# Moving 16 groups of V gathers from the tail to the steps beside the products

### What is the reference?

```python
def peer_ffn(xn, w_q, sub_keys, u, v):
    def block(xb):                                   # 128 tokens
        q = (xb @ w_q).reshape(PEER_BLOCK, PEER_HEADS, 2, PEER_HALF)
        s = jnp.einsum('thpd,hpnd->thpn', q, sub_keys).astype(jnp.float32)
        s_top, i_top = lax.top_k(s, PEER_TOPK)
...
        best, pos = lax.top_k(cand, PEER_TOPK)
        expert = jnp.take_along_axis(cand_idx, pos, axis=-1)
        g = jax.nn.softmax(best, axis=-1)
        act = jax.nn.gelu(jnp.einsum('td,thkd->thk', xb, u[expert]), approximate=False)
        return jnp.einsum('thk,thkd->td', (g * act).astype(xb.dtype), v[expert])
```

### What does the change do?

`BESIDE_TOKENS` is new: the groups of V up to number 45 now stand ahead of `BESIDE`, where 30 stood before. The second tile's weights (act, weigh, turn) and the first tile's finish move ahead of `BESIDE` as well. Groups 46 to 55 stand between the parts of the third tile's routing, groups 56 to 63 between those of the fourth. The rows of the third tile that follow have no groups between them any more, up to the third tile's weights. Costs of rows and groups are cut by a tenth. `set_of` is not edited, but its bound `LATE_TOKENS` follows the order and becomes 46.

```diff
-ROW_COST = 1.0
-TOKENS_COST = 2.0
+ROW_COST = 0.9
+TOKENS_COST = 1.8
+BESIDE_TOKENS = 46
...
-    steps += both(rows[136:256], tokens[0:30])
+    steps += both(rows[136:256], tokens[0:30]) + [act[1], tokens[30], weigh[1], tokens[31], turn[1], finish[0]]
+    steps += tokens[32:BESIDE_TOKENS]
     beside = len(steps)
-    for n, part in enumerate(route_parts(2)):
-        steps.append(part)
-        if n < 2:
-            steps.append(tokens[30 + n])
-        if n == 2:
-            steps += [finish[0], act[1]]
-        if n == 3:
-            steps.append(weigh[1])
-        if n == 4:
-            steps.append(turn[1])
-        if n > 4:
-            steps.append(tokens[27 + n])
-    n = 27 + len(route_parts(2))
+    n = BESIDE_TOKENS
+    for part in route_parts(2):
+        steps += [part, tokens[n]]
+        n += 1
     for k, part in enumerate(route_parts(3)):
-        steps += [part] + rows[256 + 2 * k:258 + 2 * k]
-        if k % 2:
-            steps.append(tokens[n])
-            n += 1
+        steps += [part] + rows[256 + 2 * k:258 + 2 * k] + tokens[n:n + 1 if n < 64 else n]
+        n = min(n + 1, 64)
     m = 256 + 2 * len(route_parts(3))
-    steps += both(rows[m:m + 4 * (64 - n)], tokens[n:64]) + [finish[1]] + rows[m + 4 * (64 - n):386]
+    steps += both(rows[m:386], tokens[n:64]) + [finish[1]]
```

### What does the profiler show before the change?

How to read it: one execution, slowest core, us unless ns; L and a number is a source line. 1 busy time by engine, 2 the same in 40 slices (tenths; PEclk the granted TensorE clock), 3 DMA queues, 4 the chain that set the end, 5 groups by cost and what they waited for, 6 DMA issues and landing times.

```text
span 3541.3 us, 46861 instructions
## 1 busy us (share of the span) xinstructions
PE 2632.1 (74%) x19064; PEld 2190.1 (62%) x19064; DVE 2147.4 (61%) x3916; ACT 1086.4 (31%) x1574; POOL 1158.3 (33%) x1028
## 2 busy tenths in 40 slices
PE   7999889999888867988879998888853232233354
PEld 7998789989877767878779877777740000000010
DVE  5554556545557799888777676658587545445300
ACT  4444445443442434343444333442320000000000
POOL 0000000000000001444334555334027776777675
PEclk9999989999999989999899999989875555565568
DMA  5554345545543436988789999778339998999898
GB/s 181 173 167 158 114 156 171 192 146 165 162 147 99 154 121 188 370 296 301 266 303 379 385 347 341 265 278 328 119 113 374 363 409 325 359 410 404 351 404 354
DMA packets 258054, 915.03 MB, mean 258 GB/s; under 512 B 31472, under 2 KB 33168, under 8 KB 257328
## 3 DMA queue, kind: packets, MB, share of 16 engines
q0 software_dynamic: 147456, 536.94, 39.8%
q1 hardware_dynamic: 110384, 375.10, 31.6%
HBM read 897.11 MB, written 14.81 MB: 258 GB/s over the span
## 4 chain that ended last, share of the span: by engine, by line
PE 46%; POOL 18%; DVE 17%; issue 8%; DMA 6%; ACT 4%; SPq 0%; DVEq 0%; ACTq 0%; POOLq 0%
PE PS L515 10%; PE PS L517 10%; PE PS L516 10%; POOL US L1966 8%; DMA US<-in_peer_u,IDX 4%; DVE WL L1311 3%; PE PS L534 3%; POOL US L1982 3%; PE PS L535 3%; PE PS L536 3%; POOL VC L1982 3%; POOL RAW L1982 3%; POOL VD L1982 3%; DVE US L1348 2%; PE PS L670 2%
## 5 line engine op out<-in xcount | busy, mean ns | idle before, releaser
L1966 POOL DMA_INDIRECT US<-in_peer_u,IDX x512 | 620.1, 1211 | 1967.8 <-DVE GW L1456 1311.8
L515 PE MATMUL PS<-XH,WH 128*128 128x256 f32 (+1 forms) x3136 | 908.8, 290 | 69.7 <-DVE WL L1311 39.2
L516 PE MATMUL PS<-XL,WH 128*128 128x256 f32 (+1 forms) x3136 | 899.2, 287 | 0.0
L517 PE MATMUL PS<-XH,WL 128*128 128x256 f32 (+1 forms) x3136 | 899.2, 287 | 0.0
L1311 DVE TENSOR_TENSOR WL<-RAW,WH 128x1024 fp32r<-128x1024 f32 x616 | 740.7, 1218 | 126.1 <-ACT WH L900 124.8
L900 ACT ACTIVATE WH<-RAW 128x1024 fp32r<-128x1024 f32 x616 | 640.2, 1051 | 428.2 <-PE PS L536 231.8
L515 PEld LDWEIGHTS PS<-XH,WH 128*128 128x128 f32 x3136 | 603.4, 192 | 105.2 <-issue 49.0
L517 PEld LDWEIGHTS PS<-XH,WL 128*128 128x128 f32 x3136 | 604.1, 193 | 0.0
L516 PEld LDWEIGHTS PS<-XL,WH 128*128 128x128 f32 x3136 | 602.5, 192 | 0.0
L1348 DVE CUSTOM_DVE_ANT_0 US<-US,HNB 128x1024 f32<-128x1024 f32 x256 | 312.3, 1225 | 299.1 <-DMA US<-in_peer_u,IDX 292.4
L1348 DVE CUSTOM_DVE_ANT_0 US<-US,HNA 128x1024 f32<-128x1024 f32 x256 | 309.8, 1219 | 61.6 <-DMA US<-in_peer_u,IDX 61.5
(11 more groups left out here) (284 smaller groups left out, 4398.4 us busy)
## 6 DMA issues: line engine op xcount, KB each, us to landing
RAW<-in_halves SPq DMA_DIRECT2D x616, 512.0 KB, 4.5
US<-in_peer_u,IDX POOLq DMA_INDIRECT x512, 6.8
HW<-in_x SPq DMA_DIRECT2D x8, 512.0 KB, 5.4
DT<-in_decay SPq DMA_DIRECT2D x16, 256.0 KB, 5.5
BV<-in_b_in SPq DMA_DIRECT2D x16, 256.0 KB, 7.2
values_seen<-VV SPq DMA_DIRECT2D x8, 512.0 KB, 2.7
rows<-HW SPq DMA_DIRECT2D x8, 512.0 KB, 2.7
HW<-rows SPq DMA_DIRECT2D x8, 512.0 KB, 4.6
```

The lines of the kernel that those rows point to most:

```text
L515: mm(PS[:, i, 0:hi - lo], wh[:, k, cols], xh[:, k, lo:hi], start=k == 0, stop=False)
L516: mm(PS[:, i, 0:hi - lo], wh[:, k, cols], xl[:, k, lo:hi], start=False, stop=False)
L517: t = mm(PS[:, i, 0:hi - lo], wl[:, k, cols], xh[:, k, lo:hi], start=False, stop=k == nk - 1)
L1966: go(out=US[:, m % NSLOT, :], out_offset=None, in_=d["peer_u_2"], in_offset=bass.IndirectOffsetOnAxis(ap=IDX[:, gb % 2, n:n + 1], axis=0)) ...
```

### How fast was the old version?

| | |
|---|---|
| median of 3 runs | 3542.47 us (3536.49 to 3546.79) |
| profiled execution | 3542.58 us, span 3541.3 us |
| TensorE matmul busy | 2632.1 us (74%) |
| VectorE busy | 2147.4 us (61%) |
| GpSimd busy | 1158.3 us (33%) |
| gathers of U and V (queue 0) | 536.94 MB |
| moved by DMA, 2300 to 2400 us | 288 GB/s |
| moved by DMA, 2500 to 2600 us, mean of its two halves | 110 GB/s |
| moved by DMA, 2800 to 2900 us | 409 GB/s |

### What happened to the run time?

New time over old: 1.0253, so slower.

The changed kernel takes 3630.98 us (median of 4 runs, 3626.09 to 3640.45) against 3543.7 us before: 1.0253 times the time, 95% interval 1.0226 to 1.0279, or 87 us more. The profiled execution spans 3629.2 us.

What follows compares the result with a forecast made beforehand. Bound by TensorE's in-order stream during the products, then by the gathers from about 2603 us: 3542 + 93 (products end later) - 67 (tail saves) = 3568 us, 8 times in 10 between 3510 and 3605 us.

Steps and rivals of the forecast that it cites:

- way to the other side: Gathers nearly alone on the queues: cycle 9 us, rows 1.4, products lose only 50 us, tail gains 98, time 3494.
- The main cause: Last 14 groups beside the products: on one set each gather waits for the sum before it, 168 us.
- What the products pay: In-order TensorE: 168 us of group cycles against some 75 us of steps, so products end some 93 us later.
- The cycle of a group: One group beside the products: 3.7 us of issues, landing of about 6, sum of 1.92, about 12 us.
- The work between the groups: Steps beside the last 14 groups: 25 cost units, some 75 us, from four spacings between 2411.90 and 2482.96 us.
- What the tail saves: After the products: 79 us of issues and some 32 us of waiting saved, 44 us taken back, net about 67 us.
- 79 us of issues for 16 groups: Tail: 64 gathers that issue 1.24 us apart leave it, saving 79 us.
- 32 us of waiting for the second tile's weights: Tail: weights are turned before the products end, so the wait until 2635 us goes, some 32 us.
- 44 us for rows of U that flow slower: Tail: 72 more rows without groups between, on four row buffers, 1.85 us each against 1.24, take back 44 us.

Runs made afterwards that it cites:

- run 29: Not a label of a run: the text says that TensorE "has run 29 sums in place of 25" when the scores start.

### Why the prediction had the direction right and the size too small

The prediction said slower as the likeliest of three (0.55), at 3568 us, in a range of 3510 to 3605. The kernel took 3631 us. It rested on three steps, and named one way to the other side.

**The main cause was named and is shown.** The change puts 14 groups of V in a row among the last products, all on one buffer set. A gather can't start before TensorE has summed the group before it, and TensorE, in order, can't go on before the gather has landed. In the changed kernel the masked scores, in which these groups stand, took 232 us in place of 99. With every other group of the run on a second, idle set, and order, bytes and sums the same, they took 142 us, and the kernel 3551.7 us in place of 3631. With the run moved back to the tail they took 100 us and the kernel 3541.2. With the sums kept and the gathers and their waits left out, 124 us. So of the 132 us that the run adds to the scores 24 are sums and 108 come with the gathers: TensorE waits 81 us ahead of the 14 sums, and its own work there takes 26 us more at a lower clock.

**What the products pay was mis-sized: 93 us forecast, 147 measured.** Three parts were wrong.
- The cycle of a group was put at about 12 us and was 14.1. The time from the first issue to the sum was 10.1 us (2443.28 to 2453.35), close to the sum of issue and landing that was used. But 13 of the 14 sums took 3.2 to 3.6 us where 1.92 was read from the trace before. TensorE's granted clock had been 0.97 in this stretch before and was 0.75 in the run, between its levels of 1.2 and 2.4 GHz; a wait of 1.3 to 7.4 us now stood ahead of each sum, and the median matmul of a sum went from 592 to 1061 ns. Over 14 cycles 2.1 us make about 30 us. The Trainium skill's page "TensorE: Matmul & The Clock Gate", in "HAM oscillation — how this bites in real kernels", describes a loop whose turns end in a wait for a DMA and whose matmuls each time restart at the low clock. The trace agrees: the clock is 0.75 with the waits and 0.95 with the gathers left out (2398 to 2523 us).
- The work between the groups was put at 75 us, by the time that the steps of the same cost had taken before. But that time held four sums of other groups too, some 9 us. The run lengthened the products by 134 us (2618.2 us without it, 2751.9 with it) and its 14 cycles took 198, so 198 - 134 = 64 us of other work lay between them.
- 14 us are not from the run: with the run back in the tail the products still end 13.7 us later than before, with the weights, the finish and two more groups among them and the earlier steps packed closer. No term of the sum stood for that. Some 12 of the 14 us have passed when the scores start, and by then TensorE has run 29 sums in place of 25, at 1.92 us some 8 us. How the rest divides was not tried; the scores' start alone lay between 2398 and 2412 us in five kernels with the same steps ahead of them.

So 93 + 30 + 11 + 14 = 148 us.

**What the tail saves was right in sum: 67 us forecast, 60 measured.** The tail fell from 937 to 877 us. The forecast added 79 us of issues for 16 groups and 32 us of waiting for the second tile's weights, and took off 44 us for rows of U that flow slower without groups between them. That slower flow was right: 24 rows in 46.0 us (3054.33 to 3100.30), 1.92 us each, where 1.85 was used. The kernel with the run back in the tail splits the 60 us: 23 with the weights, the finish and two groups, and 37 with the 14 groups, 2.6 each (3.1 by the medians of all executions). The forecast had 32 for the wait alone and 79 - 44 = 35 for 16 groups, 2.2 each. So the first part was too large and the second too small, and that the sum came out close is in part luck.

**The way to the other side did not come about.** It was a cycle of 9 us and rows at 1.4 us, for 3494 us. The queues were indeed less busy over the run (189 GB/s in place of 307), yet the cycle was 14.1 us. It is a chain of four issues, a landing and a sum, and the room that the mean shows lies in the gaps between two groups, while the sum and the next group's first issues go on; while a group landed the DMA engines were close to full.

Nor did a second set make the change pay. With two sets the products still end 51 us later than with the run in the tail (2669.6 against 2618.2), and the tail gives 35 of it back (914.1 against 879.0). The Trainium skill's page "Trainium Kernel Development and Optimization" names double buffering, under "Best Practices", as a way to overlap DMA with compute. The two-set kernel agrees: it takes 79 us less than with one set. But its 3551.7 us are still 1.003 times the time before. Even with the 56 gathers of the run left out, 29 MB that the kernel has to move, and the sums kept, it takes 3528.5 us, only 15 us less than before.

### What carries over to other kernels?

Before moving work into a gap, ask how many buffers it will have there: with one, its rate is one trip of issue, landing and use, whatever the queues have free, and an in-order engine pays for each trip that the work between doesn't fill. Cost such a trip at the clock and the durations that the engine will have while it waits, not at those of the busy stretch from which it is read. And price what the place of origin gives back by what binds there after the work has left: the tail gave back some 3 us for each group of the run that took 5 us to issue.

### What did the runs show of the hardware that was not expected?

With waits of 2.9 to 7.4 us ahead of 13 of its 14 sums, the run had a granted clock of 0.75 over 204 us, although TensorE was busy for 117 of them. The stretch before had 0.97 and no wait for a gather, and the changed kernel without the gathers and their waits had 0.95. The slower matmuls show in TensorE's busy time: 138 us in the score stretch of the changed kernel (21.4 from 2402 to 2430 us and 116.9 from 2430 to 2634) against 112 with the same matmuls and no gathers, 26 us more. So the waits cost about a third more than their own length: 81 us ahead of the 14 sums, and 26 us of slower work. Together that is 107 of the 108 us that come with the gathers.
